# Two buffers for the scan's mixed rows, and the mixing moved inside inverse levels 3 and 4

### What does this kernel compute?

```python
xprev = jnp.concatenate([shift0[:, None, :].astype(x.dtype), x[:, :-1]], axis=1)
dx = xprev - x
xr, xw, xk, xv, xa, xg = (x + dx * mu[j] for j in range(6))
...
v = xv @ w_in[2]
...
def step(S, inp):
    r_t, w_t, k_t, v_t, kk_t, a_t = inp
    sa = jnp.einsum('bhvk,bhk->bhv', S, -kk_t)
    S = (S * w_t[:, :, None, :] + sa[..., None] * (kk_t * a_t)[:, :, None, :]
         + v_t[..., None] * k_t[:, :, None, :])
    return S, jnp.einsum('bhvk,bhk->bhv', S, r_t)
```

### What does the change do?

There are now two buffers each of `mix`, `mix_high`, `mix_low` and `mix_rough`, taken in turn by the parity of the tile, so waits for the values of the tile before become waits for the tile two before. DVE mixes the rows of the next tile in two groups of four instructions: blocks 0 to 3 after the other work of level 3, blocks 4 to 7 after that of level 4, and no longer between residual and correction. POOL subtracts the next tile's rows after the second of the four `negate` steps. ACT splits the mixed rows before it takes `xs`, not after it. The three `piece` buffers are gone: the output weights go through seven rooms (two of them `mix[0]` and `mix[1]`), where there were eight. Before the first tile POOL waits for a few more early stores.

```diff
--- before.py
+++ after.py
@@ -1207,16 +1207,16 @@
         x_rows = early.x_rows
         place = nc.sbuf_base
         fac_kr = sb("fac_kr", [P, NB, P])
-        mix_high = nc.alloc_sbuf_tensor_at("a3_mix_high", [P, NB, P], FP22, offset=place)
-        place = nc.sbuf_base
-        mix = sb("mix", [P, NB, P])
-        mix_low = nc.alloc_sbuf_tensor_at("a3_mix_low", [P, NB, P], FP22, offset=place)
-        mix_rough = sb("mix_rough", [P, NB, P], BF16)
+        mix_high = [nc.alloc_sbuf_tensor_at("a3_mix_high0", [P, NB, P], FP22, offset=place), sb("mix_high1", [P, NB, P], FP22)]
+        mix, mix_low = [], []
+        for i in range(2):
+            place = nc.sbuf_base
+            mix.append(sb(f"mix{i}", [P, NB, P]))
+            mix_low.append(nc.alloc_sbuf_tensor_at(f"a3_mix_low{i}", [P, NB, P], FP22, offset=place))
+        mix_rough = [sb(f"mix_rough{i}", [P, NB, P], BF16) for i in range(2)]
         st_sample = x_rows[:, :, 0:HD]
         f, s1, s2 = sb("f", [P, NB]), sb("s1", [P, NH]), sb("s2", [P, NH])
         st_prompt = sb("st", [P, NB, HD])
-
-        piece = [sb(f"piece{i}", [P, D]) for i in range(3)]
 
         bank = lambda name: ctx.enter_context(nc.psum_tensor("a3_" + name, [P, 512], F32))
         psc, pm, pu, pch = ([bank(f"{n}{i}") for i in range(2)] for n in ("psc", "pm", "pu", "pch"))
@@ -1255,7 +1255,7 @@
         SCORE_SLOTS = (3, 7, 11, 15)
 
 
-        rooms = [a[:, :, :].rearrange("p j t -> p (j t)") for a in (fac_sb, fac_k, fac_a[1 - T % 2], sc[:, 0, 0:HH, :], sc[:, 0, HH:NH, :])] + piece
+        rooms = [a[:, :, :].rearrange("p j t -> p (j t)") for a in (fac_sb, fac_k, fac_a[1 - T % 2], sc[:, 0, 0:HH, :], sc[:, 0, HH:NH, :], mix[0], mix[1])]
         w_src = io["a_w_out"][0].rearrange("(j p) n -> p j n", p=P)
         cuts = WeightCuts(nc, sem, [(w_src, *w_out, slice(h * HALF, (h + 1) * HALF)) for h in range(2)], rooms)
 
@@ -1633,9 +1633,9 @@
                     else:
                         wait(pe, state_sum, t)
                 out, cols = pch[h][:, :], slice(h * HALF, (h + 1) * HALF)
-                nc.tensor.matmul(out, mix_rough[:, j, :], wv_low[:, j, cols], start=(j == 0), stop=False)
-                nc.tensor.matmul(out, mix_high[:, j, :], wv[:, j, cols], start=False, stop=False)
-                last = nc.tensor.matmul(out, mix_low[:, j, :], wv[:, j, cols], start=False, stop=(j == NB - 1))
+                nc.tensor.matmul(out, mix_rough[t % 2][:, j, :], wv_low[:, j, cols], start=(j == 0), stop=False)
+                nc.tensor.matmul(out, mix_high[t % 2][:, j, :], wv[:, j, cols], start=False, stop=False)
+                last = nc.tensor.matmul(out, mix_low[t % 2][:, j, :], wv[:, j, cols], start=False, stop=(j == NB - 1))
                 if j == NB - 1:
                     last.then_inc(v_filled, 1)
 
@@ -1717,10 +1717,10 @@
             def split_mix(t):
 
                 act.wait_ge(mix_ready, t + 1)
-                wait(act, v_filled, t * 2)
-                nc.scalar.copy(mix_high[:, :, :], mix[:, :, :]).then_inc(high_ready, 1)
+                wait(act, v_filled, (t - 1) * 2)
+                nc.scalar.copy(mix_high[t % 2][:, :, :], mix[t % 2][:, :, :]).then_inc(high_ready, 1)
                 act.wait_ge(high_ready, t + 1)
-                nc.scalar.copy(mix_rough[:, :, :], mix_high[:, :, :].bitcast(F32)).then_inc(rough_ready, 1)
+                nc.scalar.copy(mix_rough[t % 2][:, :, :], mix_high[t % 2][:, :, :].bitcast(F32)).then_inc(rough_ready, 1)
 
             def take(c, dst, ready, scale=1.0):
                 w = width(c)
@@ -1780,11 +1780,11 @@
                 if 0 <= c < PRE:
                     take_sa()
                 stages(t, lambda l: take_tu(t, l), after)
+                if t + 1 < PRE:
+                    split_mix(t + 1)
                 if t < TILES:
                     act.wait_ge(x_filled, t + 1)
                     take(t, xs, x_ready)
-                if t + 1 < PRE:
-                    split_mix(t + 1)
                 if c >= PRE:
 
                     act.wait_ge(d_ready, nth(c))
@@ -1801,8 +1801,8 @@
 
         @block.gpsimd
         def _(pool):
-            def negate(t):
-                for q in range(4):
+            def negate(t, qs=range(4)):
+                for q in qs:
 
                     pool.wait_ge(sc_taken, t * NB + 2 * q + 2)
                     w = width(t)
@@ -1822,18 +1822,20 @@
             def make_dx(t):
                 pool.wait_ge(x_loaded, 16 * (t + 1))
 
-                wait(pool, v_filled, t * 2)
-                nc.gpsimd.tensor_tensor(mix[:, :, :], x_rows[:, :, 0:P], x_rows[:, :, 1:P + 1], ALU.subtract).then_inc(dx_ready, 1)
+                wait(pool, v_filled, (t - 1) * 2)
+                nc.gpsimd.tensor_tensor(mix[t % 2][:, :, :], x_rows[:, :, 0:P], x_rows[:, :, 1:P + 1], ALU.subtract).then_inc(dx_ready, 1)
 
             def step(t):
                 c = t - 1
                 if t < PRE:
                     pool.wait_ge(high_ready, t + 1)
-                    nc.gpsimd.tensor_tensor(mix_low[:, :, :], mix[:, :, :], mix_high[:, :, :].bitcast(F32), ALU.subtract).then_inc(low_part_ready, 1)
+                    nc.gpsimd.tensor_tensor(mix_low[t % 2][:, :, :], mix[t % 2][:, :, :], mix_high[t % 2][:, :, :].bitcast(F32), ALU.subtract).then_inc(low_part_ready, 1)
                 if t < T:
-                    negate(t + 1)
+                    negate(t + 1, range(0, 2))
                 if t + 1 < PRE:
                     make_dx(t + 1)
+                if t < T:
+                    negate(t + 1, range(2, 4))
                 if t == SAMPLE:
 
                     pool.wait_ge(v_filled, 2 * PRE)
@@ -1847,6 +1849,9 @@
 
             negate(0)
             pool.wait_ge(early.gmul_stored, 16 * FULL)
+            pool.wait_ge(early.gadd_stored, 16 * FULL)
+            for i in range(2):
+                pool.wait_ge(early.v_stored[i], 16 * ((FULL + 1 - i) // 2))
             make_dx(0)
             low_part_of_n(0)
             old.clear(pool)
@@ -1885,13 +1890,14 @@
                 w = width(t)
                 nc.vector.transpose(tu[t % 2][0:w, heads, 1, 0:w], tu[t % 2][0:w, heads, 0, 0:w]).then_inc(turn_taken, 1)
 
-            def mix_rows(t):
+            def mix_rows(t, js=range(NB)):
 
                 dve.wait_ge(dx_ready, t + 1)
-                for j in range(NB):
-                    last = nc.vector.scalar_tensor_tensor(out=mix[:, j, :], in0=mix[:, j, :], scalar=mu[:, 3, j:j + 1],
+                for j in js:
+                    last = nc.vector.scalar_tensor_tensor(out=mix[t % 2][:, j, :], in0=mix[t % 2][:, j, :], scalar=mu[:, 3, j:j + 1],
                                                           in1=x_rows[:, j, 1:P + 1], op0=ALU.mult, op1=ALU.add)
-                last.then_inc(mix_ready, 1)
+                if js[-1] == NB - 1:
+                    last.then_inc(mix_ready, 1)
 
             def take_rs(c, q):
 
@@ -1999,6 +2005,8 @@
                         if l >= 4:
                             for q in (2 * l - 8, 2 * l - 7):
                                 first_turned(t + 1, q)
+                    if t + 1 < PRE and l in (3, 4):
+                        mix_rows(t + 1, range((l - 3) * HB, (l - 2) * HB))
                     if t == TILES and l == 3:
                         cuts.take_low(dve, 0)
                     if c >= PRE and l == 4:
@@ -2010,8 +2018,6 @@
                 stages(t, lambda l: take_m(t, l), after)
                 if t < TILES:
                     take_residual(t)
-                    if t + 1 < PRE:
-                        mix_rows(t + 1)
                     take_corrected(t)
                 if c >= PRE:
                     variance(nth(c))
```

### Where does the old version spend its time?

How to read it: one execution, slowest core, us unless ns; L and a number is a source line. 1 busy time by engine, 2 the same in 40 slices (tenths; PEclk the granted TensorE clock), 3 DMA queues, 4 the chain that set the end, 5 groups by cost and what they waited for, 6 DMA issues and landing times. The chain is left out here.

```text
span 1707.6 us, 45060 instructions; the slowest of 8 cores (1678.9 to 1707.6 us)
## 1 busy us (share of the span) xinstructions
PE 1428.7 (84%) x19096; PEld 1059.2 (62%) x19096; DVE 1105.5 (65%) x1963; ACT 866.9 (51%) x1710; POOL 414.8 (24%) x312
## 2 busy tenths in 40 slices
PE   4999999999489598888888888977775798688778
PEld 3666666666346477777776767766764455566545
DVE  5888888776685677777777777555646433346543
ACT  5777777665552454545454445433433333546433
POOL 1111111110045433333333434133301233000011
PEclk8999999999789699999999999976987899699789
DMA  7254444365963522232222222335245711822251
GB/s 211 107 199 151 150 151 150 134 235 185 278 207 125 150 77 76 77 91 86 77 77 77 76 77 89 76 100 156 76 137 196 237 62 46 237 83 87 71 171 43
DMA packets 132959, 217.25 MB, mean 127 GB/s; under 512 B 53740, under 2 KB 55564, under 8 KB 132760
## 3 DMA queue, kind: packets, MB, share of 16 engines
q1 hardware_dynamic: 132760, 214.39, 39.9%
HBM read 152.48 MB, written 61.88 MB: 126 GB/s over the span
## 5 line engine op out<-in xcount | busy, mean ns | idle before, releaser
L1711 ACT CAST a_tu<-a_pm 128x512 f16<-128x512 f32 (+1 forms) x198 | 114.9, 580 | 242.7 <-PE a_pu L1496 237.7
L1810 POOL TENSOR_TENSOR a_sc<-a_sc,masks 128x512 f32<-128x512 f32 (+1 forms) x68 | 95.4, 1404 | 331.9 <-DVE a_sc L1869 331.9
L1920 DVE TENSOR_TENSOR a_mp<-a_pm,masks 128x512 f16<-128x512 f32 (+1 forms) x198 | 127.4, 669 | 70.9 <-PE a_pm L1482 70.8
L1869 DVE TENSOR_TENSOR a_sc<-a_psc,masks 128x512 f32<-128x512 f32 (+1 forms) x130 | 80.5, 661 | 128.5 <-PE a_psc L1461 93.8
L666 POOL TENSOR_TENSOR a_rn<-a_clip,a_minus_half 128x8 f32<-128x8 f32 x34 | 55.7, 1637 | 384.0 <-DVE a_clip L730 384.0
L828 PE MATMUL a_pk<-a_wk,a_mix_high 128*128 128x512 f32 x256 | 147.1, 575 | 0.1
L1494 PE MATMUL a_pm<-a_tu,a_mp 128*128 128x64 f16 (+1 forms) x1584 | 123.7, 197 | 23.4 <-DVE a_mp L1920 21.9
L1494 PEld LDWEIGHTS a_pm<-a_tu,a_mp 128*128 128x128 f16 (+1 forms) x1584 | 103.3, 100 | 62.4 <-DVE a_mp L1920 36.5
L1637 PE MATMUL a_pch<-wv,a_mix_high 128*128 128x512 f32 x208 | 122.0, 586 | 0.8 <-issue 0.8
L1496 PE MATMUL a_pu<-a_mp,a_tu 128*128 128x64 f16 (+1 forms) x1584 | 122.2, 196 | 0.0
L1711 ACT CAST a_tu<-a_pu 128x512 f16<-128x512 f32 (+1 forms) x198 | 116.6, 589 | 0.0
(11 more groups left out here) (458 smaller groups left out, 4252.1 us busy)
## 6 DMA issues: line engine op xcount, KB each, us to landing
factors<-a_stage SPq DMA_DIRECT2D x110, 256.0 KB, 2.4
a_wr<-in_a_w_in SPq DMA_DIRECT2D x8, 2048.0 KB, 9.9
a_xs<-in_x_tiles SPq DMA_DIRECT2D x20, 516.0 KB, 4.3
tok_k<-a_kh SPq DMA_DIRECT2D x34, 256.0 KB, 3.4
tok_b<-a_bh SPq DMA_DIRECT2D x34, 256.0 KB, 3.8
early_fac_a<-factors SPq DMA_DIRECT2D x17, 512.0 KB, 4.4
early_fac_sb<-factors SPq DMA_DIRECT2D x17, 512.0 KB, 4.4
early_fac_k<-factors SPq DMA_DIRECT2D x17, 512.0 KB, 5.4
```

The source lines that it names most:

```text
L1711: last = nc.scalar.copy(half_cols(tu[t % 2][0:w, group[g], i, 0:w], b, i), src)
L1810: nc.gpsimd.tensor_tensor(a, a, m["ident"][0:w, 0:w].unsqueeze(1).to_broadcast([w, 4, w]), ALU.subtract).then_inc(nega_ready, 1)
L1869: nc.vector.tensor_tensor(sc[0:w, 0:2 + t % 2:1 + t % 2, 4 * q + e:4 * q + 4:2, 0:w], score_bank(t, q)[e][0:w, :].rearrange("p (i k c) -> ...
L1920: nc.vector.tensor_tensor(half_cols(mp[l][0:w, group[g], 0:w], b, 1), pm[g][0:w, 0:HH * w // 2].rearrange("p (h n c) -> p h n c", h=HH, c= ...
```

### How long did it take before?

| | before |
|---|---|
| time, median of 3 runs | 1706.08 us (1705.1 to 1711.25) |
| span of the profiled execution, slowest core | 1707.6 us |
| PE busy | 1428.7 us, 84% |
| DVE busy | 1105.5 us, 65% |
| ACT busy | 866.9 us, 51% |
| POOL busy | 414.8 us, 24% |
| one prompt tile of the scan (start of the mixing, 776.72 to 817.36) | 40.64 us |

### What happened to the run time?

New time over old: 1.008, so slower.

The changed kernel takes 1722.77 us (median of 7 runs) against 1706.08 us. The ratio of its runs to those of the kernel before, disturbed runs left out, is 1.008 with a 95% interval of 1.0055 to 1.0105, so about 13.6 us slower (0.008 x 1706; 9 to 18 us). The profiled execution spans 1715.1 us.

A forecast was written before the change was run, and what follows sets the result against it. A loop between PE and DVE was taken to bound every scan tile. About 2.8 us lost in levels 3 and 4 against 2.0 gained gave +0.8 us over 12 tiles, about +10 us: 1716 us, range 1701 to 1727.

The forecast's parts named there:

- The sum behind it, +0.8 us a tile: Scan tiles: mixing costs in levels 3 and 4 against the correction's gain, net +0.8 us a tile over 12 tiles.
- 2.8 lost in levels 3 and 4: DVE's mixing ahead of the masked copies of levels 4 and 5: together 1.9 to 3.6 us, most likely about 2.8.
- That the wait at the correction would go, worth 2.0 us a tile: Between residual and correction: without DVE's 4.02 us of mixing, PE's 1.98 us wait goes, about 2.0 us a tile gained.
- That the group in level 3 would be fully exposed, at 1.55 to 2.4 us: End of level 3: PE already waits 0.67 us for level 4's copy, so the first group costs 1.55 to 2.4 us.
- That the group in level 4 would cost 0.35 to 1.2 us: Ahead of level 5's copy: some 1.2 us of the second group are hidden, leaving a cost of 0.35 to 1.2 us.
- That removing the wait frees its time, with nothing else standing behind it: At the correction: PE's third group can follow the products of x at once, giving back about 2.0 us on the path.
- The rival, that the exposed group in level 3 alone makes the loss: Experiment's theory B: without level 3's group, level 0's stretch falls to 4.7 us, the tile to about 37.2; no chance given.
- That the missing room for output weights would cost nothing: Output weights: the missing room delays one load, which has slack at the scan's end; put at zero.

### Why was the prediction right in size, and where a step of it missed?

The forecast was 1716 us, within 1701 to 1727, slower by over 0.5% as the likeliest case; 1722.77 us was measured, 1.008 of before. Size and direction held. The sum behind it, +0.8 us a tile, is close to the measured +1.02, but that is luck: it is made of other terms. The forecast had two terms, 2.0 us a tile gained at the correction and 2.8 lost in levels 3 and 4. The terms it knew of cancel, and the main cause of the slowdown is one that it left out: with the wait at the correction gone, PE reaches level 0 while a 512 KB load is in flight and its own next instructions are held up behind it, 1.04 us a tile.

**That the wait at the correction would go, worth 2.0 us a tile: right.** Before the change PE waited 1.98 us there, behind 4.02 us of mixing on DVE. From the correction to level 0's first products a tile now takes 6.42 us instead of 8.73.

**That the group in level 3 would be fully exposed, at 1.55 to 2.4 us: right.** PE already waited 0.67 us for DVE's masked copy at level 4 and now waits 2.71. The group takes 2.14 us, of which 1.05 come from POOL: its first instruction takes 1.35 us while POOL subtracts on SBUF, and 0.30 us in the other group, where POOL is idle. The Trainium skill, "SBUF — State Buffer", section "SBUF: two separate sides", says that VectorE and GpSimd share one pair of ports as an exclusive lock, held for a whole instruction; it names a VectorE instruction with two SBUF inputs against a GpSimd one that reads SBUF, which is this pair. The trace agrees: DVE's first instruction ends 0.15 us after POOL's, and the three behind it take 0.34 us each.

**That the group in level 4 would cost 0.35 to 1.2 us: wrong.** This term was over-sized. The group takes 1.09 us there, with POOL idle, and DVE still waits 0.60 us for PE behind it: the cost is nil. With the group of level 3 left out and this one kept, level 4 to level 5 took 4.32 us, and 4.33 before the change. So the waits that the prediction knew of add up to a small gain: 2.04 us more at level 4 against 2.31 less at the correction.

**The clock was left out of the sum.** In most tiles PE runs at half clock (1.2 GHz) for about 3.4 us around or behind the end of its longest wait. That wait moved from the correction to level 4, and the slow stretch with it: level 0 up to its second products gets 0.92 us shorter, some 0.7 of it by the clock, and level 4 some 1.2 us longer. With the group of level 3 left out altogether the low clock falls from 3.26 to 0.50 us a tile, and the tile takes 38.22 us: 2.14 us of DVE work cost PE 3.17 us.

**That removing the wait frees its time, with nothing else standing behind it: wrong, and this is the main cause of the measured outcome.** All the above cancels, to 0.02 us a tile. What makes the kernel slower is 1.04 us a tile between level 0's second products and level 1. The load of the factors a (512 KB, 4.4 us from issue to landing) starts when PE has finished the products of x, which is just before the old wait. With the wait, the load landed 3.46 us ahead of the scores that read it; without it, 0.50 us in the mean, and PE meets it in flight. The direct wait for it is only 0.09 us a tile. The larger part, 0.66 us (0.04 before), is put down to issue, and there PE waits for its own instructions. They come in packets of 16384 bytes on a DMA queue of PE's own, and in eight traces 289 issue waits of over 0.3 us end 1.43 us behind the end of such a packet in the median (90% of them 1.26 to 1.58 us). While a load of the factors a runs hardly any packet starts: 35 in the 2.0 us from 0.5 us behind the issue of the load, 423 in the 2.0 us from 3.5 us behind it. The packet that PE needs there starts 2.19 us before level 0's second products in the kernel before, and 0.38 us after them in the kernel after. In the tile with the longest of these waits on core 4, 1.98 us, the load lands 1.21 us behind the start of those products, the packet runs from 0.71 to 1.66 us, and PE goes on at 3.05. The Trainium skill, "Runtime: NRT & Kernel Launch", section "Instruction fetch mechanics", says that a sequencer refills its instruction memory in blocks of 16 KiB through a DMA queue of its own. The trace agrees in size and queue. Of the 1.04 us, these waits are 0.71; the low clock in this stretch, 0.39 us a tile against 0.08, can be about half of the rest by an estimate from these two numbers, and what remains isn't put down to anything.

The proof is the early load. With the load started 2.8 us sooner and nothing else altered, the changed kernel's stretch falls from 5.69 us (5.76 in the first trace) to 4.80, the issue waits there from 0.63 to 0.09 us a tile, the packet that PE needs starts 1.5 us sooner, and the ratio to the kernel before falls from 1.0077 (1.0042 to 1.0111) to 0.9997 (0.9963 to 1.0031). The same early load in the kernel before leaves its stretch at 4.70 us, where it was 4.72. The small load of the decay factors, which follows, isn't the cause by itself: it is issued 1.2 us ahead of level 0's second products with and without the early load. The rival, that the exposed group in level 3 alone makes the loss, is refuted: with that group left out, the stretch in level 0 still takes 5.87 us. With the mixing put back between residual and correction, and both buffers, the early subtraction and the seven rooms kept, the kernel is at 0.9973 (0.9934 to 1.0012) of before, so none of those is to blame.

**That the missing room for output weights would cost nothing: right.** The end of the kernel behind the scan takes 421.9 us after and 422.3 before.

What stays open: how the load keeps the instruction packet from starting. Once started, a packet takes 0.97 us in the median after the change and 0.99 before, so it isn't slowed but late. Open too are 0.25 us a tile by which the two kernels with the early load still differ (40.52 against 40.27), and a start of POOL's first subtraction 2 to 3 us later in every run with the change, once in the kernel, which the added waits for early stores may cause.

### What carries over to other kernels?

A wait that an edit removes may be the time in which a load lands or instructions arrive. Before counting it as gain, look at what was issued just ahead of it, and how far ahead of its reader it lands. A wait of PE that is put down to "issue" can be checked against the instruction packets: here such waits ended 1.3 to 1.6 us behind the end of one. Work moved into a loop of two engines is free only where its own engine has time to spare: at level 4 DVE did 1.09 us of mixing and still waited 0.60 us for PE, at level 3 PE was already waiting for DVE and paid for all of it. And a wait has a second price on PE, the stretch at half clock behind it, so moving a wait is not neutral.

### What did the runs show of the hardware that was not expected?

- PE stood still for 1.98 us on core 4 in the middle of a run of products, while a 512 KB load landed and its next 16384 bytes of instructions came in. With the load 2.8 us earlier, the issue waits of that stretch fell from 0.63 to 0.09 us a tile.
- PE went on 1.43 us (median of 289 waits, 90% from 1.26 to 1.58) behind the end of an instruction packet. In the 2.0 us from 0.5 us behind the issue of a 512 KB load of the factors a, 35 packets started, and 423 in the 2.0 us from 3.5 us behind it (704 loads).
- The same four DVE instructions took 2.14 us beside a POOL instruction on SBUF and 1.09 us without one; all of the difference is in the first (1.35 us against 0.30).
- With PE's waits for DVE down to 0.7 us at most (the group of level 3 left out), the granted clock was low for 0.50 us a tile, against 2.44 us before and 3.26 after the change.
